# Moving three pieces of work inside VectorE's list in a feed-forward block that multiplies by Winograd's seven products

**Profiler page.** The page is one execution under the profiler, slowest core; times in us unless marked ns, Lnnn a source line. Parts: engine busy times, 40 slices in busy tenths (PEclk is TensorE's granted clock), DMA queues, the critical chain, the costliest instruction groups (busy, mean ns, idle before and its releaser), DMA issues.

```text
span 1487.2 us, 19430 instructions
## 1 busy us (share of the span) xinstructions
PE 1476.5 (99%) x6676; PEld 1212.7 (82%) x6676; DVE 1142.4 (77%) x1338; ACT 863.1 (58%) x1054; POOL 151.5 (10%) x286
## 2 busy tenths in 40 slices
PE   9999999999999999999999999999999999999997
PEld 7888887888888888888888888888888888888886
DVE  6878988855554587657476879999999876897897
ACT  6645455565666544656668556666666654554653
POOL 0000000050220000000000112221122221200000
PEclk9999999999999999999999999999999999999999
DMA  9755555565565655866555574555666667556555
GB/s 340 239 189 175 182 176 191 188 209 186 186 195 172 235 185 178 332 199 214 170 178 190 178 264 165 203 196 219 234 226 214 210 191 246 185 187 223 174 182 196
DMA packets 89859, 305.08 MB, mean 205 GB/s; under 512 B 13056, under 2 KB 13568, under 8 KB 88768
## 3 DMA queue, kind: packets, MB, share of 16 engines
q1 hardware_dynamic: 80144, 285.12, 57.0%
q0 software_dynamic: 9216, 18.63, 3.8%
q10 hardware_dynamic: 432, 0.45, 0.1%
HBM read 294.19 MB, written 2.10 MB: 199 GB/s over the span
## 4 chain that ended last, share of the span: by engine, by line
PE 95%; DVE 3%; issue 1%; ACT 1%; DVEq 0%; POOL 0%; ACTq 0%; POOLq 0%
PE acc L1897 10%; PE acc L1899 10%; PE acc L1898 10%; PE side L2202 5%; PE side L2204 5%; PE side L2203 5%; PE side L1897 3%; PE side L1899 3%; PE side L1898 3%; PE tr L1899 3%; PE tr L1897 3%; PE tr L1898 3%; PE acc L2202 3%; PE acc L2204 3%; PE acc L2203 3%; PE side L2190 2%
## 5 line engine op out<-in xcount | busy, mean ns | idle before, releaser
L634 ACT ACTIVATE w_hi<-raw 128x1024 fp32r<-128x1024 f32 x321 | 338.8, 1060 | 259.6 <-PE side L2204 103.0
L1123 DVE TENSOR_TENSOR w_lo<-raw,w_hi 128x1024 fp32r<-128x1024 f32 x262 | 320.7, 1227 | 201.8 <-ACT w_hi L616 197.4
L1128 DVE TENSOR_TENSOR w_lo<-raw,w_hi 128x1024 fp32r<-128x1024 f32 x333 | 399.0, 1219 | 93.5 <-ACT w_hi L634 83.9
L616 ACT ACTIVATE w_hi<-raw 128x1024 fp32r<-128x1024 f32 x262 | 276.9, 1059 | 280.7 <-PE acc L1899 164.8
L1897 PE MATMUL acc<-w_hi,xT_hi 128*128 128x512 f32 x504 | 198.3, 393 | 0.0
L1899 PE MATMUL acc<-w_hi,xT_lo 128*128 128x512 f32 x504 | 196.3, 389 | 0.0
L1898 PE MATMUL acc<-w_lo,xT_hi 128*128 128x512 f32 x504 | 196.3, 389 | 0.0
L589 POOL DMA_DIRECT2D hT_st<-h_blk x176 | 93.6, 540 | 499.1 <-DVE h_blk L1175 471.0
L1897 PEld LDWEIGHTS acc<-w_hi,xT_hi 128*128 128x128 f32 x504 | 94.6, 188 | 21.9 <-issue 2.0
L1899 PEld LDWEIGHTS acc<-w_hi,xT_lo 128*128 128x128 f32 x504 | 94.6, 188 | 20.0
L1898 PEld LDWEIGHTS acc<-w_lo,xT_hi 128*128 128x128 f32 x504 | 94.7, 188 | 19.1
(11 more groups left out here) (482 smaller groups left out, 2880.0 us busy)
## 6 DMA issues: line engine op xcount, KB each, us to landing
raw<-in_units SPq DMA_DIRECT2D x530, 512.0 KB, 4.2
hT_st<-h_blk POOLq DMA_DIRECT2D x176, 32.0 KB, 2.7
x_tok<-in_x SPq DMA_DIRECT2D x4, 512.0 KB, 5.8
qkT<-qk_blk POOLq DMA_DIRECT2D x64, 32.0 KB, 3.1
xres<-in_x POOLq DMA_DIRECT2D x1, 2048.0 KB, 11.1
m_raw<-in_mem_t POOLq DMA_DIRECT2D x1, 2048.0 KB, 8.8
mq<-in_mem POOLq DMA_DIRECT2D x1, 2048.0 KB, 15.6
x_raw<-in_x_t SPq DMA_DIRECT2D x6, 256.0 KB, 6.1
```

The costliest lines, as they stand in the source:

```text
L616: a_.activation(w_hi[:, j % RING], raw[:, j % RING], ACT.Copy).then_inc(hi_ready, 1)
L634: a_.activation(w_hi[:, v % RING], late_raw[slot], ACT.Copy).then_inc(hi_ready, 1)
L1123: v_.tensor_tensor(w_lo[:, s], raw[:, s], w_hi[:, s].bitcast(F32), ALU.subtract).then_inc(lo_ready, 1)
L1128: v_.tensor_tensor(lo[:, v % RING], late_raw[slot], hi[:, v % RING].bitcast(F32), ALU.subtract).then_inc(lo_ready, 1)
```

**Old kernel.**

- median of 3 runs: 1489.25 us (1489.09 to 1489.53)
- the profiled execution's own time: 1489.06 us
- its span, first to last instruction: 1487.2 us
- busy share of the span: PE 99%, PEld (PE's weight loads) 82%, DVE 77%, ACT 58%, POOL 10%
- granted TensorE clock: 0.999
- HBM traffic: 294.19 MB read, 2.10 MB written

**Computes.**

```
h = rms_norm(x, ffn_pre_gain[l])
gt, up = jnp.split(h @ w_ffn_in[l], 2, axis=-1)
x = x + rms_norm((jax.nn.silu(gt) * up) @ w_ffn_out[l], ffn_post_gain[l])
```

**Modification.** Three edits, none of which adds or removes an instruction that computes.

1. In `late_units`, the place of the sum for P7: from one split behind the pair's P5 at the earliest and two splits ahead of P7, to one split ahead of P5 at the earliest and three splits ahead of P7.
2. In DVE's list, `hidden_product(i - 2)` goes from step 0 of the body to step 1, in all bodies but the second.
3. `hidden_lo(i - 2)` goes from step 3 to step 4.

```diff
             if kind == "P7":
-                wanted.append((max(at["P5", g] + 1, v - 2), b12, b22, b12, 0, v))
+                wanted.append((max(at["P5", g] - 1, v - 3), b12, b22, b12, 0, v))
...
-                    if i > 1 and v == b.first:
+                    if i > 1 and v == b.first + (i > 2):
                         hidden_product(i - 2)
-                    if i > 2 and v == b.first + 3:
+                    if i > 2 and v == b.first + 4:
                         hidden_lo(i - 2)
```

**Predicted.** In bodies 3 to 8 DVE was taken as the bound from unit 321 through 325, making PE start late. 1489.06 + 2.6 (input bodies) + 0.3 (output stage) = 1492.0 us; range 1489.8 to 1493.6.

**Effect.** Run time stayed within half a per cent, up by 0.23%.

| | before | changed |
|---|---|---|
| median of 12 runs each, us | 1489.53 (1489.09 to 1490.28) | 1492.99 (1492.80 to 1493.38) |
| ratio, 95% interval | | 1.0023 (1.0015 to 1.0032) |
| the profiled execution, us | 1489.06 | 1493.29 |
| its span, us | 1487.2 | 1491.5 |

The changed kernel is slower by 3.5 us, 0.23%. The interval, 0.15% to 0.32%, is clear of zero. The time lies inside the forecast's range of 1489.8 to 1493.6, and just beyond the bound of 0.2% inside which the forecast's 1492.0 lay; since the interval holds that bound, the runs don't settle on which side of it the change lies. The two profiled executions differ by 4.2 us, but 0.6 of that arises before unit 280 (it starts at 820.70 and at 821.27 us), where nothing was changed; 3.7 us are left for the changed stages.

What follows compares the result with a forecast made beforehand.

Steps and rivals of the forecast that it cites:

- within 0.2%: Outcome that the changed kernel's time differs by no more than about 3.0 us, up to 1492.2 us; chance 0.52.
- slower: Outcome that the changed kernel lies above 1492.2 us, slower by more than 0.2%; chance 0.40.
- The product one step later: Behind split 318 in DVE's list: its 1.32 us fill idle time, split 319 still starts at 900.98, no gain or cost.
- The remainder one step later, and the wait that it hid: Split 321 comes 1.14 us sooner, but the second P6 sum's wait for split 320 is uncovered, 0.28 us on the chain.
- P7's sum: In bodies 3 to 8 it moves from split 325 to 324, one interval of 1.14 us, with no landing waited for.
- The loss per body: Bodies 3 to 8: PE's late starts lose 1.17 us instead of 0.73, +0.44 per body, 2.6 us over six.
- The output stage: Second output body: +0.47 at unit 562, less 0.2 of lateness gone at 586 and 564, sum +0.3 us.
- The loss at unit 564: Second output body: split 564, freed of its sum, is on time; about 0.1 us of lateness goes.
- the loss at unit 586: Fourth P7 of the second output body: lateness of about 0.1 us goes as its sum moves two splits up.
- The gain: Rival: split 324 comes in time, both late starts per body go, 1485.0 us; chance 0.07.
- the free sum: Rival: a sum directly behind the split it reads costs nothing extra, +0.16 us per body, 1490.4 us; chance 0.08.
- load blocked DVE: Rival, output stage: a P7 sum waiting for its b22 load holds DVE's splits, 1.7 us more, 1493.7 us; chance 0.07.

Runs made afterwards that it cites:

- e1: Kernel before with only the product moved one step later: 1489.68 us against 1489.49, ratio 1.0001.
- e7: Changed kernel without PE's wait for the seeded accumulator at the input bodies' P2 units: 1492.81 us against 1489.66 for the kernel before, ratio 1.0021.
- e2: Kernel before with only the remainder moved one step later: 1491.39 us against 1489.49, ratio 1.0012.

**Why the prediction came out right, and what was off.**

The mechanism held: the late start went from unit 321 to unit 324 in each of six bodies, and came new at unit 562. The size was forecast too small, +2.9 us for +3.5, by the two terms below. A further 0.5 of the 1.0 us between the forecast's 1492.0 and the measured 1492.99 is the base alone: the forecast started from one execution of 1489.06, and the median of the kernel before is 1489.53 in the runs of the result. The chances gave "within 0.2%" 0.52 and "slower" 0.40; the median fell just on the slower side, which the sum had not put first.

*The product one step later: right.* It fills DVE's wait, split 319 still starts when ACT's copy is done, and e1 measures nothing.

*The remainder one step later, and the wait that it hid: right.* Unit 321 is on time, the gap of 0.20 stands where it was put, and the list behind it came out almost to the last digit: from split 319 to split 324 the forecast has 12.02 us (900.98 to 913.00), the trace 12.01.

*P7's sum: right,* as the piece that turns a chain which is just too long into one that is 1.1 us too long at unit 324.

*The loss per body: mis-sized.* The forecast was 1.04 late and 0.13 behind it, 1.17 in all, for +0.44 over 0.73. Measured is 42.04 - 40.80 = 1.24, for +0.52 over 41.52 - 40.80 = 0.72: +3.1 us over six bodies, not 2.6. The term is PE's restart behind a split. I took 0.05 from unit 321, the only clear late start in the rows; unit 324 waits for two semaphores, and there it is 0.15, with 0.10 instead of 0.13 lost behind it. e7 shows that the second wait makes the difference: without it body 3 loses 1.15 us (41.95 - 40.80), close to the forecast's 1.17. The rows of before held the larger price too: split 325 ends at 915.03 and unit 325 starts at 915.18, 0.15 later, which the prediction read only as late again.

*The output stage: mis-sized,* +0.5 (103.90 - 103.38) for +0.3. PE's timeline of the changed kernel has unit 562 late as forecast, by 0.44 (0.67 from start to start) and not 0.34, with the restart of 0.15 at a unit with two waits; behind it 0.13 is lost, as forecast:

```profile
1402.42 0.39 PE L2191 MATMUL acc<-w_hi,hT_lo 128*128 128x512 f32 x1
1403.09 0.47 PE L2202 MATMUL acc<-w_hi,hT_hi 128*128 128x512 f32 x1 [0.28 <-DVE w_lo L1128]
```

The loss at unit 564 is gone as forecast, though it was 0.06 and not 0.1. One step of the forecast is wrong there: the loss at unit 586 did not go as its sum moved two splits up. From its due time to the end of unit 588 PE loses 0.19 us, where it lost 0.17 before:

```profile
1447.87 0.39 PE L2191 MATMUL side<-w_hi,H_lo 128*128 128x512 f32 x1
1448.15 0.50 PE L2189 MATMUL tr<-w_hi,H_hi 128*128 128x512 f32 x1
1448.49 0.40 PE L2190 MATMUL tr<-w_lo,H_hi 128*128 128x512 f32 x1
```

The reason is that of the bodies: the chain that ends at split 586 begins at split 582, which waits 1.49 us for ACT, and the sum stood in it before and stands in it after (split 586 comes 9.60 us behind split 582 before, 9.68 after). I had seen this in the input stage and not looked for the chain's start in the output stage. In the changed kernel the chain's first split, the moved sum and split 586 (the first of three) are these:

```profile
1437.20 1.23 DVE L1128 TENSOR_TENSOR w_lo<-raw,w_hi 128x1024 fp32r<-128x1024 f32 x1 [1.49 <-ACT w_hi L634]
...
1440.91 1.22 DVE L1146 TENSOR_TENSOR raw<-raw,raw 128x1024 f32<-128x1024 f32 x1
...
1446.88 3.49 DVE L1128 TENSOR_TENSOR w_lo<-raw,w_hi 128x1024 fp32r<-128x1024 f32 x3
```

*The rivals.* The gain fell with unit 324, the free sum with the 24 gaps and e2. No load blocked DVE: in the waits view of the second output body its longest wait is 3.9 us, for ACT's copy, none is for a landing, and PE starts late at units 562 and 586 alone.

**What to carry to other kernels.**

Where an in-order engine is nearly full, find the stretch that it works through without idle time: from the last instruction that waited for another engine to the one for which the bound engine waits. Moving a piece inside that stretch changed here which unit is late, and uncovered a wait that the piece hid; moving it out of the stretch, to where the engine idled, shortened the stretch by the piece less that wait (0.84 us), more than the 0.72 us a body that there was to gain: the kernel took 4.6 us less, while the three moves of the change cost 3.5. A list of starts, worked out from the intervals of the rows, forecast DVE's side of the change in the input bodies to hundredths of a microsecond; what the forecast missed was PE's price of the restart, and, in the output stage, a chain whose start had not been looked for.

**What the hardware showed that was not expected.**

In these traces PE restarts 0.055 us behind the end of the VectorE instruction that it waits for at units with one semaphore to wait for (321, 586), and 0.146 us at units with two (324, 325, 562). At unit 324 the first of the two had long been satisfied, since the P6 units ahead of it on PE wait for the same value; taking that wait away brought 0.146 back to 0.055 (e7). Part of it is made up behind: at unit 324 PE loses another 0.13 to 0.15 us behind the quicker restart and 0.10 behind the other.
